# The last tile's residual on two engines, and the order of the last stores

**Trace summary.** One profiled execution on the slowest core, in us unless ns is written; L12 is line 12 of the kernel. 1 busy time (PEld: TensorE's weight loads), 2 busy tenths in 40 slices (PEclk: granted clock), 3 DMA queues, 4 the chain that ended last, 5 costly groups with the idle time before them and its releaser, 6 DMA issues.

```text
span 1466.6 us, 23858 instructions; the slowest of 8 cores (1462.5 to 1466.6 us)
## 1 busy us (share of the span) xinstructions
PE 1417.5 (97%) x9302; PEld 907.8 (62%) x9302; DVE 788.8 (54%) x1434; ACT 736.5 (50%) x1264; POOL 154.5 (11%) x296
## 2 busy tenths in 40 slices
PE   5889999999999999999999999999999999999996
PEld 2546666666666666666666666666666666666664
DVE  4996211768734587521287777664651138862204
ACT  4896212446753886512344678867541244452222
POOL 2010111101111011011101111010101110101100
PEclk9999999999999999999999999999999999999998
DMA  9966974849687369678574977566969655676812
GB/s 176 164 100 111 143 116 74 143 81 177 128 144 115 67 123 217 119 115 131 95 114 83 183 141 135 87 107 146 186 112 165 110 85 89 107 125 106 141 28 92
DMA packets 47345, 178.86 MB, mean 122 GB/s; under 512 B 5248, under 2 KB 5504, under 8 KB 46720
## 3 DMA queue, kind: packets, MB, share of 16 engines
q0 software_dynamic: 42048, 153.11, 64.1%
q1 hardware_dynamic: 5184, 24.22, 5.0%
HBM read 321.24 MB, written 9.17 MB: 225 GB/s over the span
## 4 chain that ended last, share of the span: by engine, by line
PE 81%; ACT 7%; DVE 6%; DMA 4%; issue 1%; SPq 0%; DVEq 0%; ACTq 0%; POOLq 0%
PE PS L146 81%; ACT AR L146 4%; DVE AR L146 2%; DMA WR<-wts 2%; ACT L146 1%; DVE Y L146 1%; DMA Y<-xin 1%; DVE X L146 1%; ACT SQ L146 1%; DVE HNT L146 1%; ACT Y L146 1%; DVE SQ L146 1%; DMA X<-xin 0%; DVE G L146 0%; ACT RSTD L146 0%
## 5 line engine op out<-in xcount | busy, mean ns | idle before, releaser
L146 PE MATMUL PS<-HNT,WR 128*128 128x354 bf16 (+4 forms) x6144 | 947.0, 315 | 11.7 <-DVE HNT L146 5.2
L146 PEld LDWEIGHTS PS<-HNT,WR 128*128 128x128 bf16 x6144 | 601.0, 98 | 344.2 <-issue 7.5
L146 PE MATMUL PS<-AR,WR 128*128 128x354 bf16 (+1 forms) x2304 | 360.3, 315 | 8.2 <-ACT AR L146 6.5
L146 DVE TENSOR_TENSOR AR<-SIL,PS 128x354 bf16<-128x354 f32 (+1 forms) x264 | 134.7, 522 | 394.8 <-PE PS L146 272.3
L146 PEld LDWEIGHTS PS<-AR,WR 128*128 128x128 bf16 x2304 | 225.1, 98 | 133.1 <-ACT AR L146 6.9
L146 ACT ACTIVATE SIL<-PS 128x354 f32<-128x354 f32 (+1 forms) x264 | 118.7, 465 | 333.8 <-PE PS L146 248.9
L156 POOL DMA_DIRECT2D WR<-wts x292 | 154.3, 531 | 1235.9 <-PE PS L146 1207.6
L146 ACT ACTIVATE SQ<-PS 128x354 bf16<-128x354 f32 (+1 forms) x192 | 90.1, 473 | 169.6 <-PE PS L146 157.2
L146 ACT ACT_TABLE_LOAD x107 | 137.3, 1283 | 23.0 <-PE PS L146 11.1
L146 DVE TENSOR_TENSOR SQ<-SQ 128x708 bf16<-128x708 bf16 (+3 forms) x184 | 83.3, 456 | 109.2 <-ACT SQ L146 105.8
L146 PE MATMUL PS<-G,WR 128*128 128x354 bf16 (+1 forms) x768 | 119.4, 313 | 2.2 <-DVE G L146 1.8
(11 more groups left out here) (46 smaller groups left out, 412.1 us busy)
## 6 DMA issues: line engine op xcount, KB each, us to landing
WR<-wts POOLq DMA_DIRECT2D x292, 512.0 KB, 8.4
yout<-X SPq DMA_DIRECT2D x10, 712.0 KB, 11.6
Y<-xin SPq DMA_DIRECT2D x8, 712.0 KB, 11.4
HNT<-xin SPq DMA_DIRECT2D x4, 1424.0 KB, 13.8
X<-xin SPq DMA_DIRECT2D x4, 356.0 KB, 5.7
X<-xin SPq DMA_DIRECT2D x2, 712.0 KB, 13.8
yout<-X SPq DMA_DIRECT2D x4, 356.0 KB, 2.3
ostout<-OST SPq DMA_DIRECT2D x1, 408.0 KB, 2.9
```

The lines of the kernel that those rows point to most:

```text
L146: ins = make(*args, **kw)
```

**Old kernel.**

- time, median of 3 runs: 1467.46 us (1467.4 to 1467.74)
- the profiled execution: its time: 1468.32 us
- its span on the slowest core (2): 1466.6 us (all cores 1462.5 to 1466.6)
- TensorE busy: 1417.5 us (97%)
- VectorE busy: 788.8 us (54%)
- ScalarE busy: 736.5 us (50%)
- GpSimd busy: 154.5 us (11%)

**Task.**

```python
def _rmsnorm(x, w):
    xf = x.astype(jnp.float32)
    y = xf * lax.rsqrt(jnp.mean(xf * xf, axis=-1, keepdims=True) + EPS)
    return (y * w.astype(jnp.float32)).astype(x.dtype)

        f = _swiglu(_rmsnorm(x, norm_ffn_pre[i]), ffn_w_gate[i], ffn_w_up[i], ffn_w_down[i])
        x = x + _rmsnorm(f, norm_ffn_post[i])
    return x, jnp.stack(rg_conv_out), jnp.stack(rg_h_out), jnp.stack(sc_out)
```

**Patch.**

- GpSimd multiplies and adds chunks 5 and 6 and then chunk 7 of the last tile; VectorE does chunks 0 and 1, 2 and 3, and 4.
- The last tile is stored in five parts, in the order chunks 0-1, 2-3, 5-6, 4, 7.
- `ostout` is issued ahead of the last group's stores, once the short-convolution layer's states are written.
- Two semaphores, `sqrt_step` and `mult_done`, become one, `mult_step`, counting three steps; and the order list of VectorE has two entries less.

```diff
+LAST_DVE = ((0, 2), (2, 2), (4, 1))
+LAST_POOL = ((5, 2), (7, 1))
...
-                parts = 4 if st == 3 and g + 1 == NGRP and n + 1 == NTILE else 2
-                w = KC // parts
-                R = RSTD[:, n, 0:sz].unsqueeze(1).to_broadcast([128, w, sz])
-                for h in range(parts):
-                    c = w * h
+                last = st == 3 and g + 1 == NGRP and n + 1 == NTILE
+                for h, (c, w) in enumerate(LAST_DVE if last else ((0, 4), (4, 4))):
+                    R = RSTD[:, n, 0:sz].unsqueeze(1).to_broadcast([128, w, sz])
...
+            def last():
+                g, n = NGRP - 1, NTILE - 1
+                sz = size(g, n)
+                for i, (c, w) in enumerate(LAST_POOL):
+                    yv, xv = Y[:, n, c:c + w, 0:sz], X[:, n, c:c + w, 0:sz]
+                    R = RSTD[:, n, 0:sz].unsqueeze(1).to_broadcast([128, w, sz])
+                    pool.wait_ge(x_done[n], v_x(g, 2, 1))
+                    pool.wait_ge(y_done[n], v_proj(g, 3, c + w - 1))
+                    pool.wait_ge(rstd_done[n], v_norm(g, 6))
+                    pool.tensor_tensor(yv, yv, R, op=ALU.mult).then_inc(last_scaled, 1)
+                    pool.wait_ge(last_scaled, i + 1)
+                    pool.tensor_tensor(xv, xv, yv, op=ALU.add).then_inc(last_x, 1)
+                    yield (g, n)
...
-                        parts = 4 if g + 1 == NGRP and n + 1 == NTILE else 2
-                        w = KC // parts
-                        for h in range(parts):
-                            sp.wait_ge(x_done[n], v_x(g, 3, h))
-                            sp.dma_start(out=yout[NTILE * g + n, :, w * h:w * h + w, :], in_=X[:, n, w * h:w * h + w, :]).then_inc(y_out[n][h], 16)
+                        if g + 1 == NGRP and n == 0:
+                            sp.wait_ge(x_done[n], v_x(g, 2, 1))
+                            sp.wait_ge(out_state, out_count.value)
+                            sp.dma_start(out=ostout[:, :, :], in_=OST[:, :, :]).then_inc(ost_out, 16)
                             yield (0,)
-                sp.wait_ge(out_state, out_count.value)
-                sp.dma_start(out=ostout[:, :, :], in_=OST[:, :, :]).then_inc(ost_out, 16)
-                yield (0,)
+                        if g + 1 == NGRP and n + 1 == NTILE:
+                            for h, (mine, i) in enumerate(((1, 0), (1, 1), (0, 0), (1, 2), (0, 1))):
+                                c, w = (LAST_DVE if mine else LAST_POOL)[i]
+                                if mine:
+                                    sp.wait_ge(x_done[n], v_x(g, 3, i))
+                                else:
+                                    sp.wait_ge(last_x, i + 1)
+                                sp.dma_start(out=yout[NTILE * g + n, :, c:c + w, :], in_=X[:, n, c:c + w, :]).then_inc(y_out[n][h], 16)
+                                yield (0,)
```

More of the change, by code:

```diff
@@ L98 @@
     "111111100000000111111101110111110111111110011110110101101011111011111010111010110110111011101011110011010001010100111111"
-    "11"
 )
@@ L366, in build @@
         next_x_in, rows_in, states_in, ost_out = sem("next_x_in"), sem("rows_in"), sem("states_in"), sem("ost_out")
-        y_out = [[sem("y_out%d%d" % (n, q)) for q in range((2, 4)[n])] for n in range(NTILE)]
+        y_out = [[sem("y_out%d%d" % (n, q)) for q in range((2, 5)[n])] for n in range(NTILE)]
+        last_scaled, last_x = sem("last_scaled"), sem("last_x")
         proj_mm, norm_mm, up_mm, sc_mm, early_mm = map(per_tile, ("proj_mm", "norm_mm", "up_mm", "sc_mm", "early_mm"))
@@ L374, in build @@
         early_sq, early_ln, early_rstd = map(per_tile, ("early_sq", "early_ln", "early_rstd"))
-        xcb_done, gelu_done, tanh_done, a_done, sqrt_step, mult_done = map(
-            per_rg, ("xcb_done", "gelu_done", "tanh_done", "a_done", "sqrt_step", "mult_done"))
+        xcb_done, gelu_done, tanh_done, a_done, mult_step = map(
+            per_rg, ("xcb_done", "gelu_done", "tanh_done", "a_done", "mult_step"))
         lam_done = sem("lam_done")
@@ L801, in rg @@
                     act.wait_ge(a_done[n][p], 2 * i + 2)
-                    act.activation(out=v, in_=AA[:, :, 0:sz], func=AF.Square).then_inc(sqrt_step[n][p], 1)
+                    act.activation(out=v, in_=AA[:, :, 0:sz], func=AF.Square).then_inc(mult_step[n][p], 1)
                     yield at
-                    act.wait_ge(sqrt_step[n][p], 2 * i + 1)
-                    act.activation(out=v, in_=v, func=AF.Ln, scale=-1.0, bias=1.0).then_inc(sqrt_step[n][p], 1)
+                    act.wait_ge(mult_step[n][p], 3 * i + 1)
+                    act.activation(out=v, in_=v, func=AF.Ln, scale=-1.0, bias=1.0).then_inc(mult_step[n][p], 1)
                     yield at
-                    act.wait_ge(sqrt_step[n][p], 2 * i + 2)
-                    act.activation(out=v, in_=v, func=AF.Exp, scale=0.5, bias=LNHALF).then_inc(mult_done[n][p], 1)
+                    act.wait_ge(mult_step[n][p], 3 * i + 2)
+                    act.activation(out=v, in_=v, func=AF.Exp, scale=0.5, bias=LNHALF).then_inc(mult_step[n][p], 1)
                     yield at
@@ L1087, in rg @@
                     dve.wait_ge(in_step[n][p], 4 * i + 1)
-                    dve.wait_ge(mult_done[n][p], i + 1)
+                    dve.wait_ge(mult_step[n][p], 3 * i + 3)
                     dve.tensor_tensor(igv, igv, v, op=ALU.mult).then_inc(in_step[n][p], 1)
@@ L1161, in fetch @@
                     yield (at,)
+            def last():
[11 more added lines that the diff above has]
+                    yield (g, n)
             for _ in fetch():
+                pass
+            for _ in last():
                 pass
@@ L1207, in moves @@
                             yield (0,)
-                        parts = 4 if g + 1 == NGRP and n + 1 == NTILE else 2
-                        w = KC // parts
-                        for h in range(parts):
-                            sp.wait_ge(x_done[n], v_x(g, 3, h))
-                            sp.dma_start(out=yout[NTILE * g + n, :, w * h:w * h + w, :], in_=X[:, n, w * h:w * h + w, :]).then_inc(y_out[n][h], 16)
-                            yield (0,)
-                sp.wait_ge(out_state, out_count.value)
-                sp.dma_start(out=ostout[:, :, :], in_=OST[:, :, :]).then_inc(ost_out, 16)
-                yield (0,)
+                        if g + 1 == NGRP and n == 0:
+                            sp.wait_ge(x_done[n], v_x(g, 2, 1))
+                            sp.wait_ge(out_state, out_count.value)
+                            sp.dma_start(out=ostout[:, :, :], in_=OST[:, :, :]).then_inc(ost_out, 16)
+                            yield (0,)
+                        if g + 1 == NGRP and n + 1 == NTILE:
[7 more added lines that the diff above has]
+                                yield (0,)
+                        else:
+                            for h in range(2):
+                                sp.wait_ge(x_done[n], v_x(g, 3, h))
+                                sp.dma_start(out=yout[NTILE * g + n, :, 4 * h:4 * h + 4, :], in_=X[:, n, 4 * h:4 * h + 4, :]).then_inc(y_out[n][h], 16)
+                                yield (0,)
             for _ in moves():
@@ L1220, in _ @@
             for n in range(NTILE):
-                for h in range(4 if n else 2):
+                for h in range(5 if n else 2):
                     sp.wait_ge(y_out[n][h], 16 * NGRP if h < 2 else 16)
```

**Predicted.** The last 12 us, VectorE and then the stores, was taken as the bound. Free running gave 1467.5 - 2.6 - 1.0 = 1463.9 us, turns about +1.5 us; it predicted 1468.5 us, range 1463.6 to 1471.0.

**Effect.** Run time stayed within half a per cent, up by 0.16%.

| | before | after |
|---|---|---|
| time, median (22 runs each) | 1467.76 us | 1470.37 us |
| ratio of the times | | 1.0016 (95%: 1.0009 to 1.0022) |
| span of the profiled execution, slowest core | 1466.6 us (core 2) | 1468.8 us (core 0) |
| last inverse norm to last add, mean of 8 cores | 8.33 us | 10.04 us |
| last add to end of span, mean of 8 cores | 3.73 us | 4.28 us |

A forecast was written before the change was run, and what follows sets the result against it.

The forecast's parts named there:

- The two engines take turns: Last tile: two-operand fp32 SBUF operations of VectorE and GpSimd hold each other up; taken as likeliest, about +1.5 us.
- Free running: Last tile: both engines work side by side without waiting, VectorE ending 2.6 us earlier; time 1463.9 us, no separate chance given.
- GpSimd at half of VectorE's pace: Last tile: GpSimd's three chunks take 5.4 us, against 2.7 us at VectorE's pace.
- The sum of the turns: Last tile: GpSimd's 5.4 us replace 2.6 us of VectorE's work, so the last add ends near 1465.5 us.
- The tail of about 2.7 us, 1.0 us won: After the last add: state store leaves the end, last part's store issues 0.1 us later, lands within about 2.3 us.
- the case of turns: Whole time if the engines take turns: last add near 1465.5 us, with the shorter tail about +1.5 us.
- The way to a larger loss: GpSimd takes three times VectorE's time, in turns: 8.1 us for 2.6, 1472 us; slower by over 0.2% had chance 0.12.

**Why the prediction was right, and where it missed.**

**The main cause of the measured outcome:** VectorE and GpSimd take turns on these operations, so moving three of eight chunks to the slower engine made the arithmetic of the last tile 1.71 us longer (8.33 to 10.04 us from the last inverse norm to the last add); and the store order chosen for the five parts, in which a finished part stood behind unfinished ones, left a tail (last add to end of span) of 4.28 us where the early state store alone gives 2.70: 1.58 us more, against the 1.03 us that storing the states early had saved. 1.71 + 1.58 - 1.03 = 2.26 us, which is what the cores show from the last norm to the end, beside 2.3 us by the ratio of the times, 1.0016 (1.0009 to 1.0022).

- **The two engines take turns: right.** The forecast took as likeliest that a two-operand operation of one engine holds up the other's. In the changed kernel their ends alternate, and VectorE's 128x708 operation shows 2.37 to 1.51 us where it took 0.89 before. With GpSimd's four operations left out it takes 0.89 again and the last add comes 5.85 us after the norm, not 10.04; with VectorE's left out, GpSimd's last three fall from 2.21, 1.58 and 1.46 us to 1.67, 0.93 and 0.93. Free running, which would have given 1463.9 us, is ruled out. The Trainium skill, SBUF — State Buffer, section Who interferes with whom, says that a VectorE instruction with two SBUF inputs contends with a GpSimd instruction that reads SBUF, and that the port pair they share is an exclusive lock. The trace agrees, as each of VectorE's four operations beside GpSimd's ends 0.75 us after one of them. No run here changed the operands, so that the turns come from the two SBUF inputs is not shown.
- **GpSimd at half of VectorE's pace: right.** The forecast took 5.4 us for its three chunks; with VectorE's operations on the last tile left out they measure 5.1 us (1.54 + 1.67 + 0.93 + 0.93, the first counted from the end of VectorE's last add). The GPSIMD Engine Reference of the Trainium skill, section 3.1, has 1.96 times for a 2,048-column add; here it was 1.67 / 0.90 = 1.9 at 708 columns.
- **The sum of the turns: a little too large.** The forecast replaced 2.6 us of VectorE's work by 5.4 us of GpSimd's. Leaving GpSimd's work out takes 4.19 us off: its four turns in the changed kernel are 1.53 + 1.54 + 0.80 + 0.79 = 4.66 us, and VectorE's four operations beside them end 0.75 us after GpSimd's, where alone they end 0.87 us apart, about 0.5 us less in all. The chunks that left VectorE had cost it 2.48 us (8.33 - 5.85). Net 1.71 us, not 2.8.
- **The tail of about 2.7 us, 1.0 us won: the step that failed.** With the early state store and all arithmetic on VectorE the tail is just that, 2.70 us in place of 3.73. In the changed kernel it is 4.28 (3.65 to 5.13). The forecast said that the last store is issued 0.1 us after its operation and lands in 2.3 us or less, and looked at that store alone; on the slowest core it was issued 0.5 us after the last add and took 4.3 us to land. But the queue issues its stores in program order, and turn-taking undid the order of readiness. When each engine works without the other, GpSimd's first part is ready 4.66 us after the inverse norm and VectorE's second, ahead of it in the queue, at 4.86, 0.2 us later. In turns they were ready at 1458.84 and 1462.67, 3.8 us apart. So 1068 KB in four stores were issued from 1462.7 to 1464.9, and the one-chunk stores took 2.8 to 4.2 us to land. With the five stores put in the order of readiness, and nothing else changed, the tail is 2.38 us and the one-chunk stores land in 1.9 to 2.1. Part of the 4.28 is a fall of the DMA rate on three cores (to 199 GB/s at the lowest, with full DMA engines) whose cause is open; the five cores without it have a mean tail of 3.93. Nor are turns the only way into the crowd: with GpSimd's arithmetic left out, its chunks stored as they were and the order of stores as chosen, VectorE ran at its own pace and the tail was 4.37 us. Both would have shown in a forecast of every store's issue and of what is queued ahead of it: who expects the engines to take turns must redo the order in which the parts finish, and with it the queue.
- **The time.** 1468.5 us against 1467.5 before was forecast, +1.0, between the case of turns and that of free running. For the case of turns the forecast wrote +1.5, but its own terms give 5.4 - 2.6 - 1.0 = +1.8. +2.3 was measured: the work 1.1 us below the sum of the turns, the tail 1.6 above. 1470.37 lies inside 1463.6 to 1471.0, and the ratio within 0.2%, where most of the chance was put, though its interval reaches 0.22%. That the time came within 0.5 us of the sum of the turns is partly luck, as the two misses were of opposite sign. The way to a larger loss, a GpSimd at a third of VectorE's pace, did not happen: 1.9 times as long, not three.

**What to carry to other kernels.**

In this kernel, where both engines' operations read two fp32 operands from SBUF, work moved from VectorE to GpSimd wins nothing: it costs GpSimd's time and returns VectorE's, here 4.19 for 2.48 us. The order in a store queue must follow the order in which parts are really finished, and that has to be worked out anew when their engines or paces change; a finished part behind an unfinished one is stored late, in the crowd at the end. Of this change, only the early state store is worth keeping (1.03 us in the mean of the eight cores' traces, though too small for the time to show): from the last norm to the end it took 11.03 us, against 12.06 before and 12.42 for the split over two engines with its stores in the order of readiness.

**What the runs showed of the hardware that was not expected.**

- The alternation is strict and cheap: four turns each, and a VectorE operation that takes 0.89 us alone ends 0.75 us after GpSimd's; GpSimd's operations of 1.67 and 0.93 us end 1.54 and 0.8 us after VectorE's. A turn is thus about 0.13 us shorter than the operation alone; why is not shown. The multiply whose second operand is the one RSTD row repeated over the chunks waits just as the add does.
- The same one-chunk stores at the end moved 205 to 251 GB/s with full DMA engines on one core and 379 on another, in one execution. Without GpSimd's arithmetic, and the same four stores close together, other cores showed the drop (2, 6 and 7, to between 177 and 308 GB/s in stretches of 0.5 us) and core 0 moved 365 to 368. In the order of readiness no core did. The cause is open.
- When four stores came close together, the last issue in SyncE's queue took 0.74 to 0.76 us on all eight cores, in place of 0.33. The four issues started at 1462.74, 1463.17, 1463.74 and 1464.17 on the slowest core.
